# Copies on ScalarE's queue, a merge added on TensorE, a third key tile, two down steps in one bank, staged first loads

## The chip, the cores and the metric

The kernel runs on the 8 cores of one Trainium2 chip. Each core runs the same program on its own data: half of one prompt sequence (2048 positions) and 16 of the 128 samples with 8 positions each. The metric is the device time of the slowest core in microseconds. The time before is the median of 3 runs, 1520.55 us (1518.42 to 1532.64).

## The reference, cut to what matters

One layer of a decoder, for a prompt group and a sample group with shared weights:

```
z    = x @ w_in                       # conv B | C | h | q,k,v of 3 groups | gates
yc   = B * causal_conv3(C * h)
o_g, lse_g = dilated attention, (window, dilation) = (128,1), (512,4), (2048,16)
ya   = sum_g exp(lse_g) * o_g / sum_g exp(lse_g)          # per head
m    = sig(gc) * (yc @ w_conv_out) + sig(ga) * (ya @ w_attn_out)
x1   = LN(alpha * x + m @ w_o)
x2   = LN(alpha * x1 + relu(x1 @ w_up)^2 @ w_down)
```

It also returns the new key and value caches. For the samples these are the old caches moved by 8 rows (`kv_all[:, -min(window, w + t_len):]`), so nearly all of each cache is copied from one place of DRAM to another: 16 samples with 120, 504 and 2040 rows of 2 KB on every core.

## The kernel before, in words

Every engine has a program of its own that walks the same written-out lists and waits on semaphores. `SEQ` holds the front: projections of q and k (`qk`), of v (`v`), of earlier positions (`pk`, `vp`), the score, exponential, turn and weighting steps of the 24 attention units (`S`, `E`, `T`, `O`), the convolution (`c0`, `cH`, `cC`, `cB`) and the merge of the three groups (`yl`, `yw`, `ya`). Between the steps of a unit a planner (`gap`, `cost`) puts projections, by assumed costs in us. `GS` holds the gates: 8 slices of 128 columns by 5 blocks of positions, and between them the attention of the 16 samples, in four batches: four score steps (`ss`), the exponential and turn (`tp`), the weighting by values (`pv`), and a last step (`sy`). A batch is spread over 7 gate blocks. `FM` holds the output projection (`wo`, W_o), the turn of x1 (`t1`) and the channel mix: slices G of 512 hidden columns, each with up steps (`u`, 8 matmuls of 512 columns into one bank, then relu on ScalarE and the square on VectorE and ScalarE by turns) and down steps (`d`, per tile of 128 positions two halves of 4 matmuls, each added by VectorE into `X1`, line 1425). Slices 0 to 5 run one after the other; the up steps of slices 6 and 7 are interleaved, and each tile's down steps of 6 and 7 follow each other and then the tile's last norm.

The banks of PSUM: in the front two banks take all projections in turn (`pbank`); the gates use three; from `wo` on all eight go round.

Loads that convert to bf16 are issued by GpSimd, in the order of its program: weights, x turned (`xT`, 5 blocks, line 1554), earlier x (`xpT`), key tiles of the caches (`KTc`, two places, `pool_kt`, line 1566), value tiles (`Vc`, four places, line 1569), W_o (1513), w_up (1534) and w_down (1537), each with two places. A key tile for score step n + 2 is issued when step n is over; four value tiles are issued as the weighting steps of a batch end. The w_up block of slice G is issued when the up steps of G - 2 are over, its w_down block when the down steps of G - 2 are. GpSimd also does the additions of the rotation (1595, 1597), and in the merge it multiplies two of the three groups by their weights (1495).

All other transfers are SyncE's: tables, rows of the first two groups out to DRAM and back (`rows`, 1651 and 1666), new keys and values (1628, 1635, 1640), x for the residual (1715), norm parameters, y. Its 96 cache copies (`COPIES`: 16 of 120 rows, 80 of 504 or 512 rows) stand in the same program; `copy_at` (1603 to 1607) waits for a given matmul and issues the next one. They come at the `O` steps of units 2 to 5 (four each) and 6 to 20 (one each), in the convolution after `yw` (5), late in the gates (3), beside `wo` (7), and at every fourth step of the channel mix (`FMIX`, 50).

In the merge of a group of 4 row blocks VectorE multiplies the third group by its weight, adds the first two (1288, 1291, 1294) and writes `yat` in bf16; TensorE turns 8 squares of it into one bank (722); ScalarE copies the bank into `yaT`, whose positions are strided (912).

## Time and profile before

| what | value |
|---|---|
| median of 3 runs | 1520.55 us (1518.42 to 1532.64) |
| profiled execution | 1507.79 us |
| its span, slowest core (core 4) | 1506.7 us |
| spans of the 8 cores | 1476.6 to 1506.7 us |
| TensorE busy | 1200.2 us (80%) |
| VectorE busy | 741.4 us (49%) |
| ScalarE busy | 515.8 us (34%) |
| GpSimd busy | 245.9 us (16%) |
| DMA | 205.50 MB, mean 136 GB/s |

All rows below are from core 4. A timeline row begins with start and duration in us, then the engine, the line, the operation with what it writes and reads, the number of instructions merged in it, and in brackets how long the engine was idle before it and what released it. "SPq" is SyncE's queue, where a row of several issues spans the waits between them. PE is TensorE, DVE VectorE, ACT ScalarE, POOL GpSimd. All buffers lie in one arena, so names there say little, and the line tells what a row is. Where a wait is for several things, the engine named is the one that came last by the profile; where that one had long been done, it was another.

### The profile page before, as it was taken

Reading aid. Unit: us, or ns where it says so; the run is one execution under the profiler, and the core shown is the slowest. Engines: PE = TensorE matmul, PEld = TensorE weight load, DVE = VectorE, ACT = ScalarE, POOL = GpSimd, SP = SyncE. Lnnn points to the kernel's source line nnn. Section 1 sums busy time; section 2 is a strip of 40 time slices with the busy share of each in tenths; the row PEclk is TensorE's granted clock in tenths of the full one; section 3 lists DMA queues with packets and bytes.
Section 4 is the critical chain, followed back from the end, with each engine's and each line's share of the span. In section 5 each row is a group of like instructions: output and inputs, shape, how many; then the busy total and the mean of one; then the engine's idle time right before and its main releaser. Section 6 shows DMA issues by size and latency. Waiting matters only on the chain.

```text
span 1506.7 us, 22209 instructions; the slowest of 8 cores (1476.6 to 1506.7 us)
## 1 busy us (share of the span) xinstructions
PE 1200.2 (80%) x7246; PEld 622.7 (41%) x7364; DVE 741.4 (49%) x1150; ACT 515.8 (34%) x924; POOL 245.9 (16%) x203
## 2 busy tenths in 40 slices
PE   3787889669985678786859779899999998607994
PEld 2454554345542234343425334444444443203442
DVE  2564658425546443232323488555365362502888
ACT  1253445354542353131322156622412313002442
POOL 4332334300004010110100043200000000000244
PEclk9898999868998789898979989999999998958997
DMA  9968335932854186969655864599999999992112
GB/s 170 180 138 178 108 121 161 191 130 91 164 120 134 56 117 114 150 92 141 88 99 97 224 182 154 100 153 166 169 170 153 162 166 171 160 183 62 57 70 112
DMA packets 62061, 205.50 MB, mean 136 GB/s; under 512 B 6144, under 2 KB 41088, under 8 KB 57216
## 3 DMA queue, kind: packets, MB, share of 16 engines
q1 hardware_dynamic: 20656, 133.53, 35.2%
q0 software_dynamic: 41296, 70.55, 33.6%
q8 instruction: 64, 1.05, 0.3%
q14 instruction: 45, 0.37, 0.1%
HBM read 255.01 MB, written 106.89 MB: 240 GB/s over the span
## 4 chain that ended last, share of the span: by engine, by line
PE 62%; DMA 14%; DVE 8%; ACT 5%; issue 5%; another core or an unknown queue 4%; POOL 1%; DVEq 0%; ACTq 0%; SPq 0%; POOLq 0%
PE ps L577 15%; PE ps L877 15%; PE ps L863 15%; DMA arena<-kc 6%; PE ps L843 3%; DMA arena<-xmt 3%; PE ps L632 3%; PE ps L670 2%; PE ps L774 2%; DMA arena<-rows 2%; PE ps L742 1%; DMA vnew<-arena 1%; PE ps L818 1%; DMA arena<-wqk 1%
## 5 line engine op out<-in xcount | busy, mean ns | idle before, releaser
L577 PE MATMUL ps<-arena 128*128 128x512 bf16 (+2 forms) x1702 | 358.5, 360 | 64.3 <-DMA arena<-xmt 26.7
L863 PE MATMUL ps<-arena 128*128 128x512 bf16 (+1 forms) x1254 | 243.3, 350 | 60.2 <-DMA arena<-wup 57.6
L577 PEld LDWEIGHTS ps<-arena 128*128 128x128 bf16 x1760 | 159.9, 103 | 232.3 <-issue 104.1
L877 PE MATMUL ps<-arena 128*128 128x512 bf16 x1065 | 242.2, 385 | 12.2 <-DMA arena<-wdn 6.7
L1114 ACT ACTIVATE arena<-ps 128x512 f32<-128x512 f32 (+1 forms) x160 | 82.1, 529 | 319.3 <-PE ps L863 318.8
L863 PEld LDWEIGHTS ps<-arena 128*128 128x128 bf16 x1280 | 115.6, 99 | 183.0 <-issue 65.7
L1425 DVE TENSOR_TENSOR arena<-ps,arena 128x512 f32<-128x512 f32 x238 | 163.0, 690 | 45.4 <-DVE arena L1425 24.5
L877 PEld LDWEIGHTS ps<-arena 128*128 128x128 bf16 x1088 | 107.3, 99 | 141.5 <-issue 18.9
L1413 DVE TENSOR_TENSOR arena<-arena 128x512 bf16<-128x512 f32 (+1 forms) x80 | 52.3, 653 | 213.3 <-ACT arena L1114 213.3
L1060 ACT ACTIVATE arena<-ps,arena 128x512 f32<-128x512 f32 (+1 forms) x80 | 49.7, 623 | 190.0 <-PE ps L577 187.9
L1187 DVE TENSOR_REDUCE arena<-ps 128x4 f32<-128x1024 f32 x48 | 58.5, 1218 | 60.6 <-PE ps L670 60.6
L983 ACT ACTIVATE arena<-ps,arena 128x256 bf16<-128x256 f32 x192 | 75.5, 483 | 28.0 <-DVE arena L1193 21.8
L1342 DVE TENSOR_TENSOR arena<-ps,arena 128x512 f32<-128x512 f32 (+1 forms) x40 | 24.5, 611 | 117.0 <-PE ps L818 91.1
L632 PE MATMUL ps<-arena 128*128 128x256 bf16 x576 | 75.3, 289 | 3.5 <-ACT arena L935 3.2
L1595 POOL TENSOR_TENSOR arena<-arena 128x512 bf16<-128x512 f32 (+3 forms) x36 | 49.8, 1382 | 156.3 <-DVE arena L1175 133.8
L1076 ACT ACTIVATE arena<-arena 128x1024 f32<-128x1024 f32 x34 | 42.2, 1241 | 84.5 <-DVE arena L1381 84.5
L1531 POOL TENSOR_TENSOR arena<-arena 128x1024 f32<-128x1024 f32 x17 | 42.8, 2519 | 155.7 <-DVE arena L1385 155.7
L632 PEld LDWEIGHTS ps<-arena 128*128 128x128 bf16 x576 | 61.0, 117 | 14.0 <-issue 7.2
L935 ACT COPY arena<-ps 128x512 f32<-128x512 f32 (+1 forms) x72 | 37.6, 527 | 84.8 <-PE ps L577 82.6
L843 PE MATMUL ps<-arena 128*128 128x512 bf16 x266 | 63.7, 394 | 1.5 <-DVE arena L1398 0.9
L1173 DVE TENSOR_TENSOR arena<-arena 128x512 f32<-128x512 f32 (+1 forms) x36 | 24.9, 691 | 76.9 <-ACT arena L935 76.6
L742 PE MATMUL ps<-arena 128*32 128x512 bf16 (+1 forms) x128 | 32.1, 379 | 33.8 <-DMA arena<-kc 33.8
(133 smaller groups left out, 1288.8 us busy)
## 6 DMA issues: line engine op xcount, KB each, us to landing
kv512s<-c SPq DMA_DIRECT2D x16, 1008.0 KB, 6.4
kv2048s<-c SPq DMA_DIRECT2D x16, 1008.0 KB, 42.6
arena<-kc POOLq DMA_DIRECT2D x16, 832.0 KB, 16.1
arena<-vc POOLq DMA_DIRECT2D x16, 832.0 KB, 17.3
arena<-tabs SPq DMA_DIRECT2D x21, 512.0 KB, 5.2
arena<-xm SPq DMA_DIRECT2D x17, 512.0 KB, 4.6
y<-arena SPq DMA_DIRECT2D x17, 512.0 KB, 2.6
arena<-wup POOLq DMA_DIRECT2D x8, 1024.0 KB, 65.5
```

Source lines behind the costliest of these rows:

```text
L577: m = pe.matmul(ps[B.bank(key)][:, 0:n], w[:, kc, :], xsrc[:, kc, tok], start=(kc == 0), stop=(kc == KC - 1))
L632: m = pe.matmul(ps[B.bank(x)][:, 256 * v:256 * v + 256], src[:, kc, tok], w[:, kc, :], start=(kc == 0), stop=(kc == KC - 1))
L843: m = pe.matmul(ps[B.bank(key)][:, :], mix[:, f, k % 4 * 128:k % 4 * 128 + 128], Wo[:, f, hf * 512:(hf + 1) * 512], start=(f == 0), stop=( ...
L863: m = pe.matmul(ps[B.bank(x)][:, 0:n], wup_t[G % 2][:, kc, fi * 128:(fi + 1) * 128], x1B[bi][:, kc, :], start=(kc == 0), stop=(kc == KC - 1))
L877: m = pe.matmul(ps[B.bank(key)][:, :], hid[G % 2][bi][:, fi, tt % 4 * 128:tt % 4 * 128 + 128], wdn_t[G % 2][:, fi, hf * 512:(hf + 1) * 512 ...
L983: act.activation(Pr[U % 2][:, t, h, :], ps[h][:, 256 * t:256 * t + 256], AF.Exp, bias=row_tile(U, t)[:, 260 + h:261 + h], scale=SCALE).the ...
L1060: act.activation(dst, ps[B.bank(key)][:, 0:n], AF.Sigmoid, bias=bg[:, 8 * s + f:8 * s + f + 1]).then_inc(S["sg"], 1)
L1114: act.activation(r[:, 0:n], ps[B.bank(x)][:, 0:n], AF.Relu).then_inc(S["rl"], 1)
L1187: dve.tensor_reduce(mx8[:, 4 * hp:4 * hp + 4], psall[:, 1024 * hp:1024 * hp + 1024].rearrange("p (a k) -> p a k", k=256), AX.X, ALU.max).t ...
L1413: dve.tensor_tensor(hid[G % 2][bi][:, fi, :], r[:, 0:n], r[:, 0:n], ALU.mult).then_inc(S["sqd"], 1)
L1425: dve.tensor_tensor(X1[tt][:, cs], ps[B.bank(key)][:, :], X1[tt][:, cs], ALU.add).then_inc(S["acc"], 1)
L1595: pool.tensor_tensor(dst[:, 0, :], rt[0][:, 0:n], rt[1][:, 0:n], ALU.subtract).then_inc(S["rpo"], 1)
```

## The change

Six edits.

- The cache copies are issued by ScalarE, in its own program, behind its work for the step named; they wait for nothing of their own. Units 2 to 5 carry four each as before, 6 to 8 one, 9 to 20 two; five in the convolution; three late in the gates, at blocks (7,0), (7,2), (7,4); seven beside `wo`; in the channel mix every seventh step instead of every fourth (29), and the remaining nine at the down steps of slice 7.
- In the merge VectorE only multiplies, all three groups, each into bf16 in place. TensorE turns and adds: per square three matmuls with the identity accumulate the groups, 24 instead of 8, in two banks. ScalarE copies each bank plainly to `ytmp`, and GpSimd copies that into the strided `yaT`.
- `KTc` has three places; a key tile is issued for step n + 3. A batch of samples is spread over 8 gate blocks instead of 7, with score steps at blocks 0, 2, 4, 6.
- The down steps of slices 6 and 7 accumulate in one bank, 8 matmuls per half, and VectorE adds once.
- GpSimd's first loads are issued in stages: the next waits for the one before, or stands behind a rotation. The projection of earlier positions of group 0 comes after the second block of x.
- SyncE's program loses the copies and their waits; it loads the mask once the last merge copy of GpSimd is over. W_o has another place in SBUF.

```diff
-        head = proj_items(0, 0) + prev_items(0, 0) + proj_items(0, 1)
+        head = proj_items(0, 0) + proj_items(0, 1) + prev_items(0, 0)
...
-                bt, j = (k - 2) // 7, (k - 2) % 7
+                bt, j = (k - 2) // 8, (k - 2) % 8
...
-                if bt < 4 and j in (0, 1, 3, 5):
-                    GS.append(("ss", 4 * bt + (0, 1, 3, 5).index(j)))
-                if bt < 4 and j == 6:
+                if bt < 4 and j in (0, 2, 4, 6):
+                    GS.append(("ss", 4 * bt + j // 2))
+                if bt < 4 and j == 7:
...
-                FM += [("d", 6, tt), ("d", 7, tt)]
+                FM.append(("d", 7, tt))
...
+        CP = {}
+        for U in range(2, 21):
+            CP["O", U, 1] = 4 if U < 6 else 1 if U < 9 else 2
+        for x in SEQ[SEQ.index(("yw",)):]:
+            if x[0] == "cB" and x[2] < 4:
+                CP[x] = 1
+        for x in (("g", 7, 0), ("g", 7, 2), ("g", 7, 4)):
+            CP[x] = 1
+        for k in range(4, NT, 2):
+            CP["wo", k] = 1
+        for x, j in FMIX:
+            if j % 7 == 0:
+                CP[x] = 1
+        for tt in range(13):
+            CP["d", 7, tt] = 1
+        def act_copies(x):
+            for _ in range(CP.get(x, 0)):
+                if cp_left:
+                    o, i = cp_left.pop(0)
+                    act.dma_start(out=o, in_=i).then_inc(S["d_cpy"], 16)
...
         def pe_merge(x):
             c = x[1]
-            pe.wait_ge(S["yat"], c + 1)
+            pe.wait_ge(S["ys"], 3 * c + 3)
             for hc in range(2):
+                key = x + (hc,)
+                bank_free(key)
                 for s in range(4):
-                    m = pe.transpose(pbf[:, 512 * hc + 128 * s:512 * hc + 128 * s + 128], yat[:, 4 * c + s, 128 * hc:128 * hc + 128], identb)
+                    for g in range(3):
+                        m = pe.matmul(ps[B.bank(key)][:, 128 * s:128 * s + 128], merged(g)[:, 4 * c + s, 128 * hc:128 * hc + 128], identb, start=(g == 0), stop=(g == 2))
...
-            kt = KTc[n % 2]
+            kt = KTc[n % 3]
...
-                            pe.wait_ge(S["yae2"], 4)
+                            pe.wait_ge(S["yat"], 4)
...
+                    parts = (6, 7) if G == 7 else (G,)
...
+                        for P, fi in itertools.product(parts, range(4)):
+                            m = pe.matmul(ps[B.bank(key)][:, :], hid[P % 2][bi][:, fi, tt % 4 * 128:tt % 4 * 128 + 128], wdn_t[P % 2][:, fi, hf * 512:(hf + 1) * 512],
+                                          start=(P == parts[0] and fi == 0), stop=(P == G and fi == 3))
...
+                    if c > 1:
+                        act.wait_ge(S["yat"], c - 1)
+                    for hc in range(2):
+                        act.wait_ge(S["mm"], B.end(x + (hc,)))
+                        act.copy(ytmp[c % 2][:, hc], ps[B.bank(x + (hc,))].rearrange("p (s q) -> p s q", s=4)).then_inc(S["yae2"], 1)
...
         def dve_merge(c):
+            for g in range(3):
+                u, w = weighted(g, c)
+                dve.tensor_tensor(merged(g)[:, 4 * c:4 * c + 4, 0:256].rearrange("p s (h e) -> p s h e", h=4), u, w, ALU.mult).then_inc(S["ys"], 1)
...
             pool_xm(0)
+            pool.wait_ge(S["d_wq0"], 16)
             pool_wv(0)
             pool_wqk(0, 1)
+            pool.wait_ge(S["d_xm0"], 16)
+            pool_xm(1)
             for x in SEQ:
                 if x[0] in ("qk", "pk"):
                     pool_rope(x)
+                if x == ("qk", 0, 0, 1):
...
+                if x == ("qk", 0, 1, 0):
+                    pool_xm(2)
+                if x == ("qk", 0, 1, 1):
+                    pool_xm(3)
+                    pool_xm(4)
+                if x == ("pk", 0, 0):
+                    pool_w(2)
+                    pool_xp(0)
+                    pool_xp(1)
...
                 if x[0] == "yl":
                     pool.wait_ge(S["mm"], B.end(("O", 23, 1)))
                     pool_kt(1)
+                    pool_kt(2)
                 if x[0] == "ya":
-                    for g in range(2):
-                        pool.tensor_tensor(u, u, w, ALU.mult).then_inc(S["yp"], 1)
...
+                    pool.wait_ge(S["yae2"], 2 * c + 2)
+                    pool.tensor_copy(yaT[:, :, 0:TP].rearrange("p c (q s) -> p c s q", s=16)[:, :, 4 * c:4 * c + 4, :], ytmp[c % 2]).then_inc(S["yat"], 1)
...
+            sp.wait_ge(S["yat"], 4)
             sp.dma_start(out=maskd, in_=maskd_d.rearrange("p (a b) -> p a b", a=4)).then_inc(S["d_const3"], 16)
```

## Rows read from the trace of the kernel before

**Rows 1.** Windows: stretch, busy us per engine (instructions), PE clock, DMA share, GB/s.

```profile
438.00:545.00 107.00, 65.19 (x330) 30.18 (x333) 54.66 (x79) 35.51 (x51) 20.52 (x13) 0.78 0.38 108
...
965.00:1120.00 155.00, 154.21 (x776) 73.21 (x790) 84.59 (x126) 36.49 (x72) 4.28 (x8) 1.00 1.01 168
1120.00:1300.00 180.00, 172.42 (x845) 80.83 (x861) 84.74 (x126) 47.65 (x90) 2.64 (x5) 0.97 1.00 163
```

**Rows 2.** Waits of TensorE: line, releaser, us in total, times, longest.

```profile
PE ps L863 <- DMA arena<-wup: 57.6, 2, 57.2
...
PE ps L742 <- DMA arena<-kc: 33.8, 4, 13.5
```

**Rows 3.** Timeline of TensorE, end of the channel mix: start, us, [idle before <-releaser].

```profile
1272.00 32.27 PE L877 MATMUL ps<-arena 128*128 128x512 bf16 x134 [6.69 <-DMA arena<-wdn]
1304.67 1.89 PE L863 MATMUL ps<-arena 128*128 128x512 bf16 x7 [0.40 <-DMA arena<-wup]
1363.81 18.63 PE L863 MATMUL ps<-arena 128*128 128x512 bf16 x71 [57.25 <-DMA arena<-wup]
```

**Rows 4.** Timeline of GpSimd, same stretch: its weight loads.

```profile
1177.68 0.53 POOL L1537 DMA_DIRECT2D arena<-wdn  x1 [28.81 <-PE ps L877]
...
1265.86 0.53 POOL L1534 DMA_DIRECT2D arena<-wup  x1 [28.89 <-PE ps L863]
```

**Rows 5.** DMA issues of the whole span: count, KB each, median us to landing.

```profile
kv2048s<-c SPq DMA_DIRECT2D x16, 1008.0 KB, 42.6
...
arena<-wup POOLq DMA_DIRECT2D x8, 1024.0 KB, 65.5
...
arena<-wo POOLq DMA_DIRECT2D x1, 2048.0 KB, 20.5
```

**Rows 6.** Timeline of GpSimd, front: a load of x.

```profile
103.74 0.57 POOL L1557 DMA_DIRECT2D arena<-xpt  x1 [2.57 <-PE ps L632]
```

**Rows 7.** Timeline of TensorE, front: two projections.

```profile
44.79 5.39 PE L577 MATMUL ps<-arena 128*128 128x512 bf16 x15 [9.66 <-DMA arena<-xmt]
...
114.10 3.40 PE L577 MATMUL ps<-arena 128*128 128x512 bf16 x15 [0.47 <-DMA arena<-xpt]
```

**Rows 8.** Timeline of SyncE's queue: three of its copy rows.

```profile
123.30 3.75 SPq L1607 DMA_DIRECT2D kv128s<-c  x4
...
313.28 0.52 SPq L1607 DMA_DIRECT2D kv512s<-c  x1
...
973.29 322.94 SPq L1607 DMA_DIRECT2D kv2048s<-c  x50
```

**Rows 9.** Groups of the page: the down steps' additions.

```profile
L1425 DVE TENSOR_TENSOR arena<-ps,arena 128x512 f32<-128x512 f32 x238 | 163.0, 690 | 45.4 <-DVE arena L1425 24.5
```

**Rows 10.** Timeline of TensorE, last tile of the channel mix.

```profile
1483.56 1.01 PE L877 MATMUL ps<-arena 128*128 128x512 bf16 x2 [3.27 <-DVE arena L1413]
```

**Rows 11.** Timeline of GpSimd, samples: a key tile's load and W_o's.

```profile
610.62 0.57 POOL L1566 DMA_DIRECT2D arena<-kc  x1 [1.46 <-PE ps L745]
...
805.95 0.53 POOL L1513 DMA_DIRECT2D arena<-wo  x1 [23.87 <-ACT arena L1043]
```

**Rows 12.** Timeline of TensorE, samples: a score step.

```profile
635.09 1.55 PE L742 MATMUL ps<-arena 128*32 128x512 bf16 x4 [8.72 <-DMA arena<-kc]
```

**Rows 13.** Timeline of TensorE, first steps of the output projection.

```profile
841.76 14.93 PE L843 MATMUL ps<-arena 128*128 128x512 bf16 x62 [0.36 <-DVE arena L1356]
```

**Rows 14.** Timeline of VectorE, same place.

```profile
856.74 1.28 DVE L1398 SCALAR_TENSOR_TENSOR arena<-arena,ps 128x512 f32<-128x512 f32 x2 [12.88 <-PE ps L843]
```

**Rows 15.** Timeline of ScalarE, attention: the copy that stores values.

```profile
302.00 0.58 ACT L962 COPY arena<-ps 128x512 f32<-128x512 f32 x1 [15.11 <-DMA vnew<-arena]
```

**Rows 16.** Timeline of GpSimd, merge: its products.

```profile
467.60 16.33 POOL L1495 TENSOR_TENSOR arena<-arena 128x1024 f32<-128x1024 f32 x8 [27.04 <-DVE arena L1278]
```

**Rows 17.** Timeline of VectorE, beside them.

```profile
468.22 2.20 DVE L1246 SCALAR_TENSOR_TENSOR arena<-arena 128x512 f32<-128x512 f32 x1
```

**Rows 18.** Timeline of ScalarE, merge: one strided copy.

```profile
492.84 4.45 ACT L912 COPY arena<-ps 128x1024 bf16<-128x1024 bf16 x1 [7.19 <-PE ps L722]
```

More of the change, by code:

```diff
@@ L248, in build_program @@
         wts2 = ar.alloc(F32, 2, 16, 4)
-        yat = ar.alloc(BF16, 16, 256)
-        KTc.append(ar.alloc(BF16, 2, 1664))
-        ar.free(Ug[0], Ug[1], wts, wtd, wts2, yat)
+        ytmp = [ar.alloc(BF16, 2, 4, 128) for _ in range(2)]
+        KTc += [ar.alloc(BF16, 2, 1664) for _ in range(2)]
+        ar.free(Ug[0], Ug[1], wts, wtd, wts2, *ytmp)
         Vc = [ar.alloc(BF16, 13, 258) for _ in range(4)]
@@ L870, in pe_out @@
                         pe.wait_ge(S["d_wdn%d" % (G % 2)], 16 * (G // 2 + 1))
-                    for name, done in HID[G, bi].items():
-                        pe.wait_ge(S[name], done)
+                    if G == 7 and tt == 0:
+                        pe.wait_ge(S["d_wdn0"], 64)
+                    parts = (6, 7) if G == 7 else (G,)
+                    for P in parts:
+                        for name, done in HID[P, bi].items():
+                            pe.wait_ge(S[name], done)
                     for hf in range(2):
@@ L875, in pe_out @@
                         bank_free(key)
-                        for fi in range(4):
-                            m = pe.matmul(ps[B.bank(key)][:, :], hid[G % 2][bi][:, fi, tt % 4 * 128:tt % 4 * 128 + 128], wdn_t[G % 2][:, fi, hf * 512:(hf + 1) * 512], start=(fi == 0), stop=(fi == 3))
+                        for P, fi in itertools.product(parts, range(4)):
+                            m = pe.matmul(ps[B.bank(key)][:, :], hid[P % 2][bi][:, fi, tt % 4 * 128:tt % 4 * 128 + 128], wdn_t[P % 2][:, fi, hf * 512:(hf + 1) * 512],
+                                          start=(P == parts[0] and fi == 0), stop=(P == G and fi == 3))
                         m.then_inc(S["mm"], 1)
@@ L907, in act_program @@
                     c = x[1]
-                    if c == 0:
-                        for s in range(2):
-                            act.wait_ge(S["d_vst%d" % s], 16 * len(range(s, len(VOUT), 2)))
-                    act.wait_ge(S["mm"], B.end(x))
-                    act.copy(yaT[:, :, 0:TP].rearrange("p c (q s) -> p c s q", s=16)[:, :, 4 * c:4 * c + 4, :],
-                             ps[B.bank(x)].bitcast(BF16).rearrange("p (c s q) -> p c s q", c=2, s=4)).then_inc(S["yae2"], 1)
+                    if c > 1:
+                        act.wait_ge(S["yat"], c - 1)
+                    for hc in range(2):
+                        act.wait_ge(S["mm"], B.end(x + (hc,)))
+                        act.copy(ytmp[c % 2][:, hc], ps[B.bank(x + (hc,))].rearrange("p (s q) -> p s q", s=4)).then_inc(S["yae2"], 1)
+                act_copies(x)
             act_gates()
             act_out()
+            assert not cp_left
         def row_tile(U, t):
@@ L1651, in sp_program @@
                         sp.dma_start(out=dst, in_=row_pair(U)).then_inc(S["d_row%d" % (U % 3)], 16)
-                    if 2 <= U < 6:
-                        for _ in range(4):
-                            copy_at(B.end(x))
-                    elif 6 <= U < 21:
-                        copy_at(B.end(x))
                     if U == 11:
@@ L1692, in sp_program @@
                 sp.dma_start(out=lnt[:, j, :], in_=lnp[2 + j].partition_broadcast(128)).then_inc(S["d_lnt"], 16)
-            for x, j in FMIX:
-                if j % 4 == 0:
-                    copy_at(B.end(x if x[0] == "u" else x + (1,)))
-            while left:
-                copy_at(B.end(("u", 7, 0, 0)))
             for tt in range(NT):
```

67 lines of the change are left out of this document (22 added, 45 removed).

## The prediction

> **What bounds the kernel now.** I read the stretches first. From 965 to 1300 us, the channel mix, TensorE is busy 154.21 of 155 us and then 172.42 of 180, and the DMA engines stand at 1.01 and 1.00 with 168 and 163 GB/s [rows 1]: TensorE sets the pace, and the transfers have no room left beside it. Then I read what TensorE waits for. Three transfers stand out: w_up 57.6 us, the key tiles of the caches 33.8 us [rows 2], and w_down 6.69 us [rows 3]. The timeline shows the first and the third as one thing: TensorE starts again at 1272.00 when a w_down block has come, at 1304.67 for a w_up block and at 1363.81 for the last one, with 57.25 us idle before it [rows 3]. GpSimd had issued that w_down at 1177.68 and that last w_up at 1265.86 [rows 4], so they took 94 and 98 us. GpSimd's queue lands its blocks in order of issue; between 1304.67 and 1363.81 there were two, so one block of 1 MB [rows 5] needs about 30 us there. A block of x of the same size took 10 us when copies were few: issued at 103.74 [rows 6], used from 114.10 [rows 7]. What lies beside the weights is 50 cache copies of 1 MB [rows 5] that SyncE issues from 973.29 on [rows 8]. The long wait is therefore copies against weights, and not work of TensorE.
>
> The profiled execution took 1507.79 us (span 1506.7 and 1.1 around it); the median shown is 12.8 us above it. I make the sum on the profiled one and add the 12.8 again.
>
> **Channel mix.** The change keeps one copy in 7 steps instead of 4: 29 instead of 50 in the 322.94 us of that row [rows 8], 9 more go behind the last down steps, 12 into the attention stage. Copies and twelve weight blocks asked for 50 + 12 MB in it, 192 GB/s, above the 163 to 168 that flow; now it is 29 + 12, 127 GB/s. Copies that run take 168 minus the weights' 33 GB/s (1 MB in 30 us), so one copy lasts 7.6 us, and 29 of them 220 of 323 us; in the other third a block needs 10 us. The critical block is the last w_up: it can be issued only when the up step of slice 5 is over, and is used one down step and one up tile later, about 31 us (1265.86 to 1304.67 less the 6.69 us stall is 32). ScalarE has no work in down steps, so it issues the two copies of that step at its start, when the one before may still run: 2.7 MB, 20 us, in which 0.65 MB of the block lands, and the rest in 4, with 2 for completion: 26 us against 31. I take the whole 57.6 + 6.7 us as gone, and 2 us more: after a stall 15 matmuls took 5.39 us, later 3.40 [rows 7]. Sum: -66; bounds -40 (a 25 us stall stays) and -68. The last w_down is issued one down step later and used after ten up tiles, which took 18.63 us [rows 3], with no new copy beside it: its 10 us hide.
>
> **Last two slices in one bank.** The matmuls stay 16 per tile (8 per half); 34 of the 238 additions go, 0.69 us each [rows 9], 23.5 us of VectorE. Most of it lies beside TensorE. It counts where TensorE waits for VectorE, in the last five tiles (3.27 us in front of the last one [rows 10]): 5 times 2 times 0.69, -7; bounds -3 and -12. Late next is the chain of the last norm, which stays.
>
> **Key tiles.** A tile is issued when a score step frees its place, and four value tiles go ahead of it in GpSimd's queue: issued at 610.62 [rows 11], used at 635.09 after a wait of 8.72 [rows 12], 24.5 us for what TensorE reached in 15.8, three gate blocks. With a third tile the one behind the values is needed six blocks later, about 31 us. The 33.8 us go, with 2 us of slow restart for three of the waits; I leave 3 us: -37, bounds -25 and -40. GpSimd's wait in front of a tile moves on with it; the value loads queued behind it are issued no later relative to their use.
>
> **End of the gates.** Eight blocks per batch instead of seven put the last sample step four blocks later, while the end of the gates stays. W_o, issued at 805.95 [rows 11], had 36 us until 841.76 [rows 13]; four blocks less, one of them short, at 15.8 / 3 us each, leave some 20, for a load that took 20.5 [rows 5], with three copies beside it, and with ln rows and x rows, which SyncE issues at once because it no longer waits for copies. Against that: VectorE started on the first output tile only at 856.74 [rows 14], although TensorE had it 11 us before; what was late is the first x row, behind copies on SyncE's queue. So W_o may come 12 us late and x no longer 11: 0, bounds -11 and +25. The rule to weigh here is the Trainium skill's, DMA: Bandwidth & Descriptors, section "Issuing engines are not separate DMA queues": transfers of any issuing engine share the same 16 DMA engines, and more issuers save only issue time. By it the new queue brings these 11 us not as bandwidth; by the row they are an order of service. With the rule alone this term would be +12 and the sum 12 us worse.
>
> **Issues on ScalarE.** On SyncE a small copy's issue took 3.75 us for four, a large one's 0.52 [rows 8]. ScalarE gets 43 in the attention stage (16 small, 27 large): 15 + 14 = 29 us of its time. A block of 3 us behind an output step delays the evacuation of TensorE's two banks by a part of that. I take +5; bounds 0 and +25. In the channel mix eight banks cover 0.52 us, elsewhere it is the same price. SyncE's small stores leave the copies behind: ScalarE once waited 15.11 us for the store of the values [rows 15]. But twice as many copies run there now. I take nothing; bounds -15 and +10.
>
> **Merge.** Removed: GpSimd's eight products, 16.33 us [rows 16], during which VectorE's multiply-adds took 2.20 us [rows 17], about 6 us on its path; ScalarE's strided copy, 4.45 us four times [rows 18], now two plain ones. Added: 16 small matmuls per group, about 2 us each time; a strided copy on GpSimd whose price no row has (between a product's 2 us and twice 4.45), which again slows VectorE; GpSimd's waits for the value stores and for ScalarE, with only the value loads queued behind them; ScalarE's wait for the copy two groups back, which is over by then; SyncE's wait for the last of these copies, with the mask behind it, for which VectorE's gates wait, about +3; a second key tile beside the 4 MB of rows, about +4. Together -2; bounds -10 and +12.
>
> **Front.** x's second block is waited for 9.66 us [rows 7]. Staged, it needs only 3.5 MB of weights and x ahead instead of 4.6: some 12 us earlier; but later blocks are issued only when rotations of earlier ones are done, and a block alone needs 10 us, and the first score step now waits for the keys computed just before it. -5, bounds -12 and +3. Behind GpSimd's two new waits lie only loads and rotations of data not there yet.
>
> **Sum.** -66 - 7 - 37 + 0 + 5 - 2 - 5 = -112: 1395.8 profiled, 1408.6 on the median's scale.
>
> **The rivals.** *Weights still late*: GpSimd's queue keeps its 33 GB/s beside any copy, ScalarE bunches copies at the start of each down step, and W_o meets three copies. For it: 98 us for one block [rows 3, 4]. Against it: 127 GB/s asked is below 163. It leaves 30 us of the w_up stall and 15 at W_o: 1409 + 45 = 1454. The Trainium skill, same page, section "Queues, rings and completion order", has each DMA engine take turns between queues by packets, which makes for this rival, as a third queue is one more turn; no row of this trace has three. *More*: the x rows, the store of values and the front all come early and W_o is not late, -30: 1379. For it the 15.11 us row [rows 15]. *Slower*: ScalarE is held by each issue until the transfers ahead have room, so that its evacuations stop TensorE. Place: the attention stage and the last tiles. It decides from (112 + 15) / 96 = 1.3 us per issue, all on the path; 1.5 us would give 1409 + 1.5 * 96 = 1553. Against it: 0.52 us on SyncE, where 50 issues ran ahead of their transfers without a longer issue [rows 8]. *Nothing gained*: the copies are as many as before, and if transfers set the whole time, less in the mix is more elsewhere: 1520. Against it: the DMA share from 438 to 545 us is 0.38 [rows 1], so transfers don't set the whole time.
>
> **How the numbers follow.** Chances: forecast 0.63, weights late 0.17, more 0.12, slower 0.03, nothing 0.05. The time is the forecast's, 1409. The range 1385 to 1450 takes in the forecast's bounds, part of "more" and part of "late", and leaves out about 0.2. One per cent is 15 us, about what a measurement of this kernel tells from no change: faster 0.93, same 0.04, slower 0.03.
>
> **What would show it.** Right: no wait of w_up over 10 us, DMA share below 1 in the mix, key waits under 5 us in total, additions 204 instead of 238, the tail short by 7. Wrong: a w_up wait of 30 us, TensorE waiting for W_o behind the gates, TensorE's waits on ScalarE's evacuation above those of before in the attention stage, or GpSimd's strided copy above 9 us.

## The result, and the profile after

The changed kernel takes **1463.29 us**, 0.9604 of the kernel before (interval 0.9542 to 0.9665), or some 57 to 60 us less where 112 were forecast; the range ended at 1450. Single runs of this program in which one die's cores ran slower are left out of all comparisons. The profiled execution took 1466.09 us, on core 6 (span 1465.0).

First what TensorE waits for in it; columns as in [rows 2]:

```profile
PE ps L725 <- ACT arena L928: 43.3, 9, 22.0
...
PE ps L603 <- DMA arena<-wcv: 18.1, 1, 18.1
PE ps L870 <- DMA arena<-wo: 17.1, 1, 17.1
PE ps L658 <- ACT arena L968: 16.8, 3, 13.9
...
PE ps L603 <- DVE arena L1376: 8.6, 1, 8.6
```

The two rows of [rows 2] are gone: nothing is left for w_up, and the keys' rows together fell from 33.8 to 1.7 us. In their place stand the convolution's weights (wcv), W_o, and ScalarE in the attention stage. The windows show where that is; columns as in [rows 1], the first fence the kernel before (core 4), the second the changed one (core 6):

```profile
265.00:340.00 75.00, 47.86 (x424) 33.24 (x424) 25.52 (x41) 31.50 (x70) 10.79 (x13) 0.77 0.72 175
340.00:438.00 98.00, 90.02 (x786) 50.19 (x796) 53.60 (x87) 51.60 (x112) 2.69 (x5) 0.92 0.47 102
```

```profile
265.00:370.00 105.00, 49.79 (x425) 34.22 (x425) 24.90 (x40) 31.63 (x70) 11.78 (x14) 0.67 0.86 172
370.00:472.00 102.00, 92.09 (x786) 50.65 (x795) 53.65 (x87) 51.95 (x114) 2.69 (x5) 0.92 0.94 155
472.00:582.00 110.00, 62.31 (x378) 34.73 (x386) 47.71 (x74) 23.10 (x54) 15.23 (x6) 0.78 0.56 128
...
1054.00:1297.00 243.00, 241.73 (x1203) 114.20 (x1227) 119.72 (x179) 68.64 (x131) 4.30 (x9) 1.00 0.56 126
```

The first rows of both hold the same work (424 and 425 matmuls, 48 and 50 us of TensorE), in 75 us before and in 105 after; the DMA share is 0.86 and then 0.94 in place of 0.72 and 0.47. In the channel mix the picture is the other way round: 1.01 and 1.00 in [rows 1], now 0.56, with TensorE busy 241.73 of 243 us.

Who waits in those 105 us stands in the timelines of GpSimd, ScalarE and TensorE (start, us, engine, line, operation; in brackets the idle time ahead of it and what ended it):

```profile
289.93 1.26 POOL L1637 TENSOR_TENSOR arena<-arena 128x512 f32<-128x512 f32 x1 [15.17 <-DMA k2048p<-arena]
...
314.29 0.45 POOL L1637 TENSOR_TENSOR arena<-arena 128x128 f32<-128x128 f32 x1 [19.34 <-DMA k2048p<-arena]
...
324.38 0.58 ACT L995 COPY arena<-ps 128x512 f32<-128x512 f32 x1 [21.55 <-DMA vnew<-arena]
...
327.89 0.60 PE L725 MATMUL ps<-arena 128*128 128x65 bf16 x8 [21.97 <-ACT arena L928]
353.57 0.60 PE L725 MATMUL ps<-arena 128*128 128x65 bf16 x8 [10.18 <-ACT arena L928]
```

GpSimd's rotation waits until SyncE's store of the keys has left its tile, ScalarE until the store of the values has, and TensorE until ScalarE comes back. In all GpSimd waits 40.5 us for stores of keys, where it waited 6.2 in the kernel before. The issues tell the same; columns as in [rows 5]:

```profile
arena<-wup POOLq DMA_DIRECT2D x8, 1024.0 KB, 21.3
...
arena<-wcv POOLq DMA_DIRECT2D x4, 768.0 KB, 35.8
k2048p<-arena SPq DMA_DIRECT2D x4, 512.0 KB, 31.4
...
arena<-wo POOLq DMA_DIRECT2D x1, 2048.0 KB, 35.5
```

A store of 512 KB lands after 31.4 us, the weights of the convolution after 35.8, W_o after 35.5 against 20.5 in [rows 5]; w_up came down.

To set kernels side by side I take, on each of the eight cores, points that stand at the same work in every kernel: the issue of four transfers, and three moments of TensorE (its turn of the merge's last group, the end of the gates, its first matmul of the output projection). The loads of the mask and of W_o would not do, as the change itself moves them: the mask from 2.9 us ahead of the merge's last turn to 8.1 us behind it, W_o from 35.5 us ahead of the end of the gates to 19.2. The table has the mean over the cores of the stretches between the points, in us, worked out from one trace of each kernel; single cores differ by some us.

| stretch | before | after | e1 | b6 |
|---|---|---|---|---|
| start to first wcv load | 275.4 | 287.1 | 278.6 | 277.3 |
| to the load of the merge's rows | 157.3 | 175.3 | 161.9 | 159.3 |
| to the turn of the merge's last group | 100.3 | 108.0 | 93.7 | 91.6 |
| to the end of the gates (samples) | 297.6 | 272.9 | 272.5 | 268.8 |
| to the first matmul with W_o | 0.1 | 13.7 | 13.0 | 0.9 |
| to the last w_up load | 422.8 | 424.5 | 424.0 | 416.2 |
| to the first store of y | 137.0 | 69.9 | 69.9 | 70.0 |
| to the end | 100.2 | 98.5 | 120.9 | 99.8 |
| span | 1490.7 | 1449.8 | 1434.5 | 1383.8 |

After against before: +29.7 up to the rows, +7.7 in the merge, -24.7 in the samples, +15.3 from the end of the gates to the last w_up load, -67.1 in the channel mix's end, -1.7 in the tail: with rounding -40.9, the difference of the spans. e1 and b6 are kernels of the next section.

### The profile page after: what moved, and what is told of

Its sections match the earlier page's. It is cut to its first block, busy times and chain, and to the rows that moved or that the text cites. A ratio compares the mean times of both kernels' runs of the same rounds, so it can differ in the third digit from the quotient of the medians.

```text
span 1465.0 us, 22103 instructions; the slowest of 8 cores (1436.1 to 1465.0 us)
## 1 busy us (share of the span) xinstructions
PE 1197.1 (82%) x7310; PEld 628.3 (43%) x7428; DVE 731.6 (50%) x1116; ACT 504.4 (34%) x928; POOL 244.1 (17%) x199
## 4 chain that ended last, share of the span: by engine, by line
PE 61%; DMA 18%; DVE 8%; ACT 5%; issue 5%; POOL 1%; SPq 0%; ACTq 0%; DVEq 0%; POOLq 0%
PE ps L908 15%; PE ps L890 15%; PE ps L603 15%; DMA arena<-wcv 3%; DMA arena<-xmt 3%; DMA arena<-xm 3%; PE ps L658 3%; DMA k2048p<-arena 2%; PE ps L696 2%; DMA arena<-wg 2%; DMA vnew<-arena 2%; PE ps L870 2%; PE ps L801 2%; DMA arena<-wv 2%; PE ps L845 2%
## 5 line engine op out<-in xcount | busy, mean ns | idle before, releaser
L908 PE MATMUL ps<-arena 128*128 128x512 bf16 x1065 | 236.9, 380 | 4.1 <-DVE arena L1447 2.8
L1459 DVE TENSOR_TENSOR arena<-ps,arena 128x512 f32<-128x512 f32 x204 | 139.7, 690 | 35.1 <-DVE arena L1459 24.0
L1447 DVE TENSOR_TENSOR arena<-arena 128x512 bf16<-128x512 f32 (+1 forms) x80 | 66.2, 828 | 156.2 <-ACT arena L1148 156.2
L870 PE MATMUL ps<-arena 128*128 128x512 bf16 x266 | 64.4, 398 | 17.4 <-DMA arena<-wo 17.1
L725 PE MATMUL ps<-arena 128*128 128x65 bf16 x384 | 21.4, 203 | 59.4 <-ACT arena L928 43.3
```

The lines of the kernel that those rows point to most:

```text
L870: m = pe.matmul(ps[B.bank(key)][:, :], mix[:, f, k % 4 * 128:k % 4 * 128 + 128], Wo[:, f, hf * 512:(hf + 1) * 512], start=(f == 0), stop=( ...
L908: m = pe.matmul(ps[B.bank(key)][:, :], hid[P % 2][bi][:, fi, tt % 4 * 128:tt % 4 * 128 + 128], wdn_t[P % 2][:, fi, hf * 512:(hf + 1) * 512 ...
L1447: dve.tensor_tensor(hid[G % 2][bi][:, fi, :], r[:, 0:n], r[:, 0:n], ALU.mult).then_inc(S["sqd"], 1)
L1459: dve.tensor_tensor(X1[tt][:, cs], ps[B.bank(key)][:, :], X1[tt][:, cs], ALU.add).then_inc(S["acc"], 1)
```

## The experiments

Each run below is a kernel with a label of its own; a time is that of the slowest core in us, and a stretch is one of the table above. My theory T1 after the result: each stage has its room for copies, and the twelve copies moved into attention units 9 to 20 go past it there. The rival T2: the queue of their own does it, side by side with SyncE's stores.

**e1_one_per_unit.** One copy a unit again.

```diff
-            CP["O", U, 1] = 4 if U < 6 else 1 if U < 9 else 2
+            CP["O", U, 1] = 4 if U < 6 else 1
-            if j % 7 == 0:
+            if j % 6 == 0:
-            CP["d", 7, tt] = 1
+            CP["d", 7, tt] = 2 if tt < 3 else 1
```

> The changed kernel with one copy a unit in attention units 9 to 20, as before the change, in place of two; the twelve that are left go to the channel mix (every sixth step in place of every seventh, and two at the first three down steps of the last slice). The changed kernel loads the merge's rows at 471.74 on its slowest core, 33.7 us later than the kernel before. Theory T1 (the doubled bytes of the copies in units 9 to 20 hold up the loads and small stores beside them): the rows load within some 8 us of before's 438, and the time falls by about 30, to some 1435; the channel mix gives back at most 5 of it. Theory T2 (the copies on a queue of their own, side by side with SyncE's, hold up SyncE's small stores however many they are): the rows load at 460 or later, the time within 8 us of 1463.

Measured: rows loaded at 440.6 in the mean, 21.7 earlier than after, and the merge's stretch fell from 108.0 to 93.7; the key store's landing fell from 31.4 to 9.5 us. T1's first number came. The time, 1446.18, came 11 us short of T1's: the tail grew from 98.5 to 120.9 us. Sixteen copies stood there, and the issues and ScalarE's waits from 1300 us on show what they did:

```profile
y<-arena SPq DMA_DIRECT2D x17, 512.0 KB, 12.0
...
k2048p<-arena SPq DMA_DIRECT2D x4, 512.0 KB, 9.5
```

```profile
ACT arena L1110 <- DMA y<-arena: 43.9, 5, 24.0
```

The stores of y landed after 12.0 us in place of 2.7, and ScalarE waited 43.9 us for their tiles. It is the attention stage's mechanism in another place.

**e2_syncE_queue.** The changed kernel's copies at the same places, issued by SyncE.

```diff
+            def copies_at(x, mm):
+                for _ in range(CP.get(x, 0)):
...
+                        sp.wait_ge(S["mm"], mm)
+                        sp.dma_start(out=o, in_=i).then_inc(S["d_cpy"], 16)
```

> The changed kernel with the same copies at the same places, issued by SyncE, each behind a wait on the step's matmuls, in place of ScalarE. T1 (bytes): the rows still load at 460 to 475, the time within 10 us of 1463. T2 (a queue of their own): the copies now stand in line with the small stores, so the rows load at 430 to 445 and the time falls by 20 to 35. In the channel mix, with 29 copies in place of 50: if their number made the weights come in time, the wait for wup stays under 3 us; if it was the queue, it comes back (57.6 us in the kernel before) and the time goes to over 1500.

Measured: rows at 465.1, so the queue is not what costs; and no wait for w_up or w_down of 2 us or more, so fewer copies are what ended those waits. The whole time (1495.29) is not compared: four of its cores had a granted clock of 0.883 to 0.888, where those of after had 0.910 to 0.923.

**e3_before_on_scalarE.** The kernel before, its copies issued by ScalarE at before's places (the same list CP, with before's counts).

```diff
-                    sp.wait_ge(S["mm"], mm)
-                    sp.dma_start(out=o, in_=i).then_inc(S["d_cpy"], 16)
+                    act.dma_start(out=o, in_=i).then_inc(S["d_cpy"], 16)
```

> The kernel before with its copies at its own places and in its own number (19 in units 9 to 20 and behind, 50 in and after the channel mix's start), issued by ScalarE in place of SyncE; nothing else is changed. T1 (bytes): the rows load within 8 us of 438. T2 (a queue of their own): the rows load at 455 or later. In the channel mix: if the number of copies is what made the weights late, the wait for wup stays at 45 to 70 us and the time within 20 us of 1520; if the queue is, the wait goes to under 15 us and the time falls by 40 to 60.

Measured: 1510.52; rows at 438.1 in the mean against 432.6. The stretch from wcv to the rows grew from 157.3 to 162.8: the queue alone costs 5.5 us (2 to 6.5 in the other kernels with one copy a unit). TensorE's first wait shows that it does not help the weights either:

```profile
PE ps L884 <- DMA arena<-wup: 50.3, 4, 28.2
```

The three kernels together: T1 holds, T2 falls, but for these 5 us. The Trainium skill, DMA: Bandwidth & Descriptors, section "Issuing engines are not separate DMA queues", says that transfers of all issuing engines run on the same 16 DMA engines; 57 us of w_up's wait before and 50 here agree.

**e4_no_gate_copies.** The three copies of the last gate slice go to the tail.

```diff
-        for x in (("g", 7, 0), ("g", 7, 2), ("g", 7, 4)):
-            CP[x] = 1
```

> The changed kernel without the three copies in the last gate slice; they move to the last slice's down steps. TensorE waits 17.11 us for W_o in the changed kernel, whose load is issued at 838.62 and lands 35.5 us later. If the three copies beside it make it late: landing 22 us or less, the wait under 4 us, and the time falls by 10 to 16. If the load is late for the shorter stage alone (issued late, with the norm rows and the first residuals beside it): landing over 30 us, the wait 12 to 18 us, the time within 4 us of 1463.

Measured: W_o lands after 20.5 us, its wait is gone, and the way from the end of the gates to the last w_up load falls from 438.2 to 419.0. So three copies beside it made W_o late, not the shorter stage. They held up the residual's first rows too, for which VectorE waits in the changed kernel:

```profile
874.88 15.44 PE L870 MATMUL ps<-arena 128*128 128x512 bf16 x62 [17.11 <-DMA arena<-wo]
...
886.42 1.28 DVE L1432 SCALAR_TENSOR_TENSOR arena<-arena,ps 128x512 f32<-128x512 f32 x2 [26.30 <-DMA arena<-xm]
```

VectorE takes the first tile 11.5 us after TensorE began (15.0 in [rows 13] and [rows 14]); in e4 it is 3.3, and TensorE ends the wait. The forecast of the time, 10 to 16 less, did not come: the two runs took 1458.97 and 1471.51, as the tail, now with twelve copies, took 106.4.

**k1_two_tiles.** (On b3_sixth, below.) Two key tiles in the wider spacing.

```diff
-            kt = KTc[n % 3]
+            kt = KTc[n % 2]
-                if x[0] == "ss" and x[1] + 3 < NSEQ:
+                if x[0] == "ss" and x[1] + 2 < NSEQ:
```

> b3_sixth with two key tiles as before the change, in the changed kernel's wider spacing of the samples (a group of four over eight gate steps in place of seven). If the third tile is what ended the waits for the keys (33.8 us in the kernel before): 15 to 30 us of them come back and the time goes up by as much. If the spacing alone did it: waits under 8 us, time within 8 us of b3_sixth.

Measured: 1456.60 against 1436.61, ratio to before 0.9547 against 0.9414, and the wait is back:

```profile
PE ps L769 <- DMA arena<-kc: 26.6, 3, 10.4
```

The stretch to the end of the gates is 290.0 us against 270.4: the third tile is worth 20 us. Against the 297.6 of before, some 8 are left for the wider spacing and all else that differs there.

**b1_spread, t1_apart, f1_front_before, b2_mask_later.** b1 puts the twelve and the three in the channel mix and slice 7's first steps; the other three each change one thing in it.

```diff
+            CP["O", U, 1] = 4 if U < 6 else 1
+            if j % 5 == 0:
+        for x in (("u", 7, 1, 0), ("u", 7, 2, 0), ("u", 7, 3, 0)):
```

> The changed kernel with one copy a unit in units 9 to 20 and none in the last gate slice; the twelve and the three go to the channel mix (every fifth step in place of every seventh: 41 in place of 29) and to three up steps of the last slice, so that the last slice's down steps keep nine, as in the changed kernel. Theory A (each stage is slowed by the copies that stand in it, and the channel mix up to slice 5 has room for 41): rows load at 435 to 445, no wait for W_o over 4 us, no wait for wup or wdn over 3 us, the last down tiles to the end 98 to 102 us as in the changed kernel, in all 1400 to 1415. Theory B (the channel mix has no room; 50 copies made its weights late in the kernel before): a wait for wup or wdn of 10 to 40 us comes back, in all 1420 to 1450.

Measured: 1424.81, ratio 0.9434. Attention, W_o and the tail (98.2) came as theory A has them, but theory B's wait came too, at slice 7's w_up, whose loads now took 42.3 us in the median:

```profile
1283.92 16.45 PE L890 MATMUL ps<-arena 128*128 128x512 bf16 x61 [10.92 <-DMA arena<-wup]
```

Room in the mix lies between 34 copies (e1, no such wait) and 41.

```diff
-                FM.append(("d", 7, tt))
+                FM += [("d", 6, tt), ("d", 7, tt)]
```

> b1_spread with the last two slices' down products apart again, slice 6 and slice 7 each in a bank of its own and added to the residual one after the other. If the joint bank saves what was forecast, the time from the first wdn of slice 7's issue to the end is 7 us longer (range 3 to 12) than b1_spread's; if the stores of the output and the last norm set the pace there, as the changed kernel's trace suggests, 0 to 3 us longer.

Measured: 1431.51 (ratio 0.9478); the tail takes 109.7 us against 98.2, 11.5 longer. That is more than the forecast's 7, and yet the tail after is only 1.7 shorter than before's, in which the slices are apart too. TensorE's waits in the tails of before, of after and of t1, and the group of VectorE's squares in t1's (busy us, mean ns), hold the answer:

```profile
PE ps L877 <- DVE arena L1413: 3.3, 1, 3.3
PE ps L877 <- ACT arena L1114: 0.9, 1, 0.9
```

```profile
PE ps L908 <- DVE arena L1447: 2.8, 1, 2.8
```

```profile
PE ps L906 <- DVE arena L1445: 7.7, 3, 2.9
PE ps L906 <- ACT arena L1146: 2.8, 3, 1.4
PE ps L906 <- DVE arena L1457: 0.9, 2, 0.5
```

```profile
L1445 DVE TENSOR_TENSOR arena<-arena 128x512 bf16<-128x512 f32 x9 | 20.2, 2243 | 2.5 <-ACT arena L1146 2.5
```

The square (L1445) takes 2243 ns; in the tail of the kernel before it took 683. With slow squares and 28 additions more in the tail TensorE waits 11.4 us in t1, 8.6 of them for VectorE, against 2.8 with the joint bank; before, with fast squares, it waited 4.2 us in all, and more than that the joint bank could not bring there. b7 and b8 follow the squares up.

f1 takes the front of the kernel before.

```diff
-        head = proj_items(0, 0) + proj_items(0, 1) + prev_items(0, 0)
+        head = proj_items(0, 0) + prev_items(0, 0) + proj_items(0, 1)
```

> b1_spread with the first loads and the order of the first units as before the change. If staging pays what was forecast, the first cast wait and what follows come out 5 us later, and so does the end. If it only trades one wait for another (xm first, then xq, xm and wqk, as the changed kernel's trace suggests), the time at which the prefix's units begin is within 2 us, and the end too.

Measured: first wcv load at 274.7 in the mean (b1 277.1), 1417.50 against 1424.81. Staging brings nothing and may cost 2 us (the times also hold a granted clock of 0.912 on b1's slowest core). TensorE's timeline in the changed kernel shows why:

```profile
32.27 3.40 PE L603 MATMUL ps<-arena 128*128 128x512 bf16 x15 [2.30 <-DMA arena<-xmt]
45.77 1.87 PE L603 MATMUL ps<-arena 128*128 128x128 bf16 x16 [3.15 <-DMA arena<-xqt]
56.53 6.54 PE L603 MATMUL ps<-arena 128*128 128x512 bf16 x16 [5.63 <-DMA arena<-xmt]
```

The wait of 9.66 us in [rows 7] is now three waits of 11.08 us together.

b2 takes VectorE's wait for the mask from ahead of the first gate product to its use.

```diff
-            dve.wait_ge(S["d_const3"], 32)
+            if bt == 0:
+                dve.wait_ge(S["d_const3"], 32)
```

> b1_spread, and VectorE waits for the mask and the float identity of the samples ahead of the samples' first product, in place of ahead of the first gate product. In the changed kernel the gates' second block waits 8.62 us on VectorE, whose first product stands behind that load, and the load behind GpSimd's last copy. If that wait is the price of the moved load: the 8.62 (5.9 in the kernel with one copy a unit) falls under 2.5 us and the time is 4 to 7 us under b1_spread. Rival (VectorE is late for the last products of the merge and its two clears, the load lands within them): under 2 us.

Measured: TensorE's wait ahead of the second gate block went from 6.3 to 3.53, 1416.01 in all. So some 2.8 us were the mask's; the rest is VectorE's clears behind GpSimd's last copy, as the rival had it. The 8.8 us in the whole time are not all this: core 2 of b1, which set its time, had that clock of 0.912.

**b3_sixth, b4_front_before, b5_wo_stage, b6_rooms.** All on b2, with copies counted per stage:

```diff
+            if j % 6 == 0:
+        for j in range(7):
+            CP["u", 7 - j % 2, (j + 1) // 2, 0] = 1
+        for k in (4, 6, 7, 8, 10, 11, 12, 14, 15, 16):
```

That is b3: 34 in the mix, seven at the first up steps of slices 6 and 7, ten in W_o's stage, nine in the tail. b4 is b3 with the front of the kernel before. b5 goes back to three at the up steps, with 34 and fourteen (`for k in range(3, NT)`); b6 has three, ten and 38 (`if j % 16 in (0, 5, 11)`).

> b2_mask_later (the mask's wait moved) with every sixth step of the channel mix in place of every fifth (34 copies in place of 41, which left TensorE waiting 10.9 to 15.3 us for wup); the seven go to the first up steps of the last two slices (seven there in place of three) and to W_o's stage (ten in place of seven). If 34 is within the room of the channel mix: no wait for wup or wdn over 3 us, first wdn of slice 7 to first store 41 to 46 us (55 to 56 with 41 copies), time 1400 to 1407. If the seven only move the wait (W_o's stage or slice 7's weights late instead): 1410 to 1420.

> b3_sixth with the first loads and the order of the first units as before the change. With 41 copies that was 0 to 4 us faster by the mean over the cores. If the staging costs something: 2 to 5 us under b3_sixth; if nothing: within 2 us of it; if it pays what was forecast: 5 us over it.

Measured: b3 1436.61 (ratio 0.9414), b4 1435.48 (0.9406). No gain: the seven held up slice 7's weights by 10.6 us, and the tail took 118.5. b4 says again that the staging is worth nothing.

```profile
PE ps L890 <- ACT arena L1148: 14.1, 1, 14.1
PE ps L908 <- DMA arena<-wdn: 10.6, 1, 10.6
```

> b2_mask_later with 34 copies in the channel mix (every sixth step) in place of 41, three at the up steps of slice 7 and nine at its down steps as in b2_mask_later; the seven that are left go to W_o's stage, a copy at each of its steps from the fourth on (14 in place of 7). In b3_sixth ten stood there and the stage's neighbours did not move; the seven at slices 6 and 7 held up slice 7's weights by 10.6 us and, through the stores of the output, ScalarE by 14. If W_o's stage has room for 14: no wait for wup or wdn over 3 us, from the issue of the last wdn to the first store 41 to 43 us, from there to the end 98 to 100, ratio to the kernel before 0.922 to 0.930 (b2_mask_later 0.9375). If it has not, the residual's loads or the first weights of the channel mix come late and the ratio stays at 0.935 to 0.945.

Measured: 1422.72, ratio 0.9387 (0.9352 to 0.9423). The way from the last w_down load to the first store and the tail came as hoped (40.6 and 98.2), W_o's stage did not: the residual's loads landed after 19.7 us (8.7 with ten copies), and TensorE's waits for ScalarE there rose to 34.4 us. Fourteen are too many.

> b5_wo_stage with ten copies in W_o's stage in place of 14 (14 held up the residual's loads: landing 19.7 us in place of 4.5, and TensorE 20 us longer on ScalarE) and 38 in the channel mix in place of 34 (41 left a wait of 10.9 to 15.3 us for wup). If each stage's room is what decides: 0 to 8 us of wait for wup, W_o's stage as in b3_sixth, ratio to the kernel before 0.923 to 0.932. If the two stages share one store of late bytes, so that four more in the one show as a wait in the other: 0.935 to 0.942.

Measured: **1402.55, ratio 0.9212 (0.9167 to 0.9256)**; the mix has no wait for w_up or w_down of 2 us or more. In its windows from the rows' load to slice 7 the DMA share stays under 0.9, where [rows 1] have 1.01:

```profile
443.00:545.00 102.00, 67.68 (x399) 37.08 (x404) 48.55 (x74) 25.81 (x58) 19.58 (x8) 0.83 0.43 119
545.00:786.00 241.00, 215.31 (x1308) 114.60 (x1330) 82.36 (x127) 73.58 (x115) 28.08 (x36) 0.94 0.80 117
786.00:880.00 94.00, 77.83 (x415) 36.84 (x422) 71.50 (x129) 43.86 (x58) 25.13 (x13) 0.96 0.88 206
880.00:1222.00 342.00, 331.97 (x1692) 158.22 (x1725) 177.40 (x264) 113.58 (x199) 22.87 (x19) 1.00 0.84 163
```

The same 96 copies in other places, with the mask's wait moved as in b2, make 0.9604 into 0.9212.

**u1_late_doubles.** The changed kernel, one copy in units 9 to 13, two still in 14 to 20.

```diff
+            CP["O", U, 1] = 4 if U < 6 else 1 if U < 14 else 2
```

> The changed kernel with one copy a unit in units 9 to 13, where SyncE's stores of the new keys and values stand, and two still in units 14 to 20; the five that are left go to the channel mix (every sixth step). In the changed kernel the rows load at 462.3 in the mean of the cores, with one copy in all the units at 440.6. If the loss hangs on those stores (their staging tiles come free late, and GpSimd and ScalarE wait for them): rows load at 441 to 448, and the convolution's weights, issued behind that, still come late (a wait for wcv of over 10 us). If it is the sum of the bytes wherever they stand: 7 in 12 of the 22 us stay, 452 to 456.

Measured: rows at 439.0, the first theory's number, and the convolution's weights are still late; 1435.59.

```profile
491.72 0.56 PE L603 MATMUL ps<-arena 128*128 128x2 bf16 x16 [19.29 <-DMA arena<-wcv]
```

So the loss is not the sum of the bytes: five copies beside the key and value stores cost the 23 us up to the rows, and the other seven hold up the merge: 107.8 us there against 93.7 in e1.

**b7_behind_relu, b8_tail_syncE.** On b6, the tail's nine copies issued behind the up steps' relu (b7, whose edit is shown), and by SyncE ahead of each tile's store (b8).

```diff
-            CP["d", 7, tt] = 1
+            CP["u", 7, tt % 4, tt // 4 + 1] = 1
```

> b6_rooms with its last nine copies issued by ScalarE behind the last relu and square of each tile's up steps, in place of behind the square root of the last norm, which stands ahead of the relu. In the changed kernel and all kernels after it VectorE's square of 128x512 takes 2.24 us in the last tiles, 0.68 in the kernel before: it begins 0.2 us after GpSimd's product of 2.35 us and ends with it, and ScalarE's relu ahead of it stands behind the issue of a copy (0.52 us). If the issue is what makes the square late: the squares take 0.69 us in most tiles, VectorE gets 1.6 us a tile back, and first store to end takes 84 to 93 us in place of 98 to 100. If the squares are late for the joint bank alone: over 97 us.

> b6_rooms with its last nine copies issued by SyncE, each ahead of a tile's store and behind the wait for the tile's matmuls, in place of ScalarE. If the issue on ScalarE is what makes VectorE's squares late: as b7_behind_relu, 84 to 93 us from the first store to the end; unless the stores, now behind the copies on one queue, come late and ScalarE waits for them (over 5 us on a store): then 95 to 110.

Measured: 1408.83 (0.9279) and 1406.58 (0.9277). In both the squares are back at 684 and 683 ns, so the issue ahead of the relu was the cause; but the tail takes 101.0 and 98.5 us, not 84 to 93, and neither ratio is better than b6's. GpSimd's and VectorE's timelines, first of the changed kernel, then of b8:

```profile
1371.72 2.36 POOL L1573 TENSOR_TENSOR arena<-arena 128x1024 f32<-128x1024 f32 x1 [4.95 <-DVE arena L1419]
1371.94 2.68 DVE L1447 TENSOR_TENSOR arena<-arena 128x512 bf16<-128x512 f32 x1 [0.37 <-ACT arena L1148]
```

```profile
1337.29 0.68 DVE L1446 TENSOR_TENSOR arena<-arena 128x512 bf16<-128x512 f32 x1
...
1337.52 2.67 POOL L1572 TENSOR_TENSOR arena<-arena 128x1024 f32<-128x1024 f32 x1 [4.24 <-DVE arena L1418]
```

A square that begins 0.22 us behind GpSimd's product ends 0.5 us behind it; one that begins 0.23 ahead takes 0.68. What b8's tail does with the time saved stands in the group of its additions, whose idle time TensorE now ends:

```profile
L1458 DVE TENSOR_TENSOR arena<-ps,arena 128x512 f32<-128x512 f32 x28 | 18.9, 688 | 16.9 <-PE ps L906 16.9
```

TensorE waits 2.8 us for VectorE in the tail with the slow squares (after) and 2.7 with the fast ones (b8), so in both its own work sets the pace of the tiles, and time given back to VectorE only turns into waiting. The joint bank has another use: it leaves VectorE so much room that the slow squares cost nothing, where with the slices apart (t1) they do. A tail with the joint bank and without copies was not measured.

## Why the prediction was wrong, step by step

- **Issues on ScalarE** is the step that failed, in the sentence "But twice as many copies run there now. I take nothing; bounds -15 and +10". The 5 us for the queue were right (5.5 by e3). The doubling cost 22 us up to the rows and 14 in the merge (after less e1: 462.3 to 440.6, 108.0 to 93.7; by u1 five of the twelve copies make the first and seven the second). I had looked at how full the DMA engines are after attention ([rows 1], 438 to 545 us, 0.38), not in units 9 to 20, where the kernel before already has 0.72, and not at who holds a tile until a small store has landed. [rows 15] showed that wait, 15.11 us; I counted it as a gain to come. It became 21.55.
- **End of the gates** failed too: forecast 0, measured +15.3 (422.9 to 438.2 from the end of the gates to the last w_up load). W_o came late by 13.7, as the step had priced it (12). The 11 us set against that did not come: the residual's rows had left SyncE's copies behind, and were still late beside the three copies. e4 takes both away, -3.9 against before. The other value that the step weighed, +12, was the nearer one.
- **Merge**: without the doubling the stretch is 6.6 us shorter (100.3 to 93.7 in e1; forecast -2, within the bounds), about half of it from the first to the last group's turning (48.4 to 44.9). The second key tile, named as a late comer (+4), does stand ahead of the convolution's weights in GpSimd's queue, but the wait for these is 18.1 us in the changed kernel, 4.9 in e1 and gone in b6 with the same tile: attention's backlog makes it. GpSimd's strided copy, which no row had priced, takes 4.5 us, and the mask behind it cost the +3 forecast (2.8 by b2).
- **Key tiles** was right in kind and over-sized: the waits for keys fell from 33.8 to 1.7 us, but the stretch by 24.7 only (28.8 in b6), where 37 were forecast. 20 of it are the third tile's (k1). A part of the rest went to a wait that the step did not have, that for VectorE at the gates' start (8.6 us in the changed kernel, 3.5 in b6).
- **Channel mix** was right: no wait for w_up or w_down, DMA share 0.56, -67 by the stretches against -66. e2 and e3 say that it is the number of copies and not their queue.
- **Last two slices in one bank**, forecast -7, measured -1.7. The additions are 204, as forecast. The step counted five tiles in which TensorE waits for VectorE; before's tail has one such wait, that of [rows 10], and 4.2 us in all, of which 2.8 are left. The copies' issues on ScalarE made VectorE's squares slow, which the step did not see, but in the joint bank this costs nothing (b7, b8).
- **Front**, forecast -5, brought nothing: in the kernels with before's first loads the first wcv load comes 2.4 us (f1 against b1) and 3.8 us (b4 against b3) earlier. The wait moved to later blocks.

Two of the signs that it named for being wrong came: TensorE waits 17.1 us for W_o, and in the attention stage 43.3 us for ScalarE's copies (L928), where it waited 28.7 before. Of the rivals, *weights still late* came nearest with 1454, and for a part of its reason: W_o did meet three copies (13.7 of the 15 us priced). Its place for the rest was wrong; in the channel mix nothing was late, the small stores of the attention stage were. *Nothing gained* had the right point (less in the mix is more elsewhere) and too large a size. The row set against it covered a stretch in which none of the moved copies runs.

In b6, where the copies stand within each stage's room, the spans are 106.9 us below those of before, near the forecast's -112. The channel mix (-67.0) and the keys (-28.8) bring most of it. That the sum comes so near is in part luck: the merge (-8.7) and the way from the end of the gates to the last w_up load (-5.8) brought more than forecast, the front and the tail nothing.

## What to carry to other kernels

Moving bulk transfers from a stage where they are in the way is not a gain until their new places are priced: read there, row by row, which tile waits for a small transfer to land, and how full the DMA engines are in that very stretch, not in another one. Count such transfers per stage, and find each stage's room by two kernels on either side of it (here 38 to 41 in the channel mix, 10 to 14 at W_o). Measure stages between points that the change does not move. When one engine's saving does not show, see first whether the others wait for it at all. When an engine saves less than counted, look for an instruction of it that has become longer.

## What the runs showed of the hardware

- Four stores of 512 KB landed after 31.4 us in the median while the DMA share was 0.97 (after, 245 to 325 us); after 9.5 to 13.8 at 0.82 to 0.84 (e1, 240 to 300; before, 245 to 300). On the copies' own queue (e2) it was 22.5 at 0.93 (240 to 300): a queue apart did not protect them, nor did a joint one.
- A VectorE square, both of whose inputs are in SBUF, that begins within a GpSimd product lasts until about its end (2.24 us in the mean in place of 0.68). The additions, with one input in PSUM, take 0.68 to 0.69 in the same tails. The Trainium skill, GPSIMD Engine Reference, section "1. Specifications", has GpSimd's SBUF interfaces shared with VectorE, with contention for, among others, VectorE instructions with two SBUF inputs; the trace agrees, by the 2.24 us. An issue of 0.52 us on a third engine decided on which side of the other's start it began.
- A strided copy of 128x1024 two-byte elements takes about as long on GpSimd as it took on ScalarE (4.53 against 4.45 us, [rows 18]). The group in the changed kernel, with its busy us and mean ns:

```profile
L1538 POOL COPY arena<-arena 128x1024 bf16<-128x1024 bf16 x4 | 18.1, 4534 | 94.6 <-ACT arena L944 94.6
```
